# Scaling the one-hot rows of a product-key mixture on GpSimd instead of VectorE and ScalarE

## What was changed

Before, VectorE made two fifths of the scaled rows itself, in four instructions of 128 x 128 with comparison and scaling in one; for the others it compared four tokens at once into a raw buffer, and ScalarE scaled them, in four instructions. After, VectorE compares four tokens at once into the raw buffer for all spreads, and GpSimd scales four tokens in one multiplication of 128 x 512, with `g` broadcast along the row. ScalarE has no part in it. GpSimd's program follows `gate_steps()`; its row fetches are set between the multiplications, so a fetch that reuses a slot is issued after the multiplication of the following spread and no longer right after the dot product. The rings of buffers keep their sizes (three scaled, two raw).

```diff
@@ vector_program
                     jk, j_before = hot_j_ring.take(q0, ("spread", q0))
-                    ik, i_before = hot_i_ring.take(q0, ("spread", q0))
+                    rk, r_before = hot_raw_ring.take(q0, ("hot_i", q0))
                     w.wait_ge(*at("gij_copy", (q0 // P, 2)))
-                    for ev in i_before:
+                    for ev in r_before:
                         w.wait_ge(*at(*ev))
-                    if scale_here(q0):
-                        for j in range(4):
-                            last = e.tensor_scalar(hot_i_mem[:, ik, j, :], const("iota"), i_t[:, q + j:q + j + 1],
-                                                   g_t[:, q + j:q + j + 1], ALU.is_equal, ALU.mult)
-                        last.then_inc(*up("hot_i_v", q0))
-                    else:
-                        rk, r_before = hot_raw_ring.take(q0, ("hot_i_a", q0))
-                        for ev in r_before:
-                            w.wait_ge(*at(*ev))
-                        e.tensor_tensor(hot_raw_mem[:, rk], lanes, i_t[:, q:q + 4].unsqueeze(2).broadcast_to(wide),
-                                        ALU.is_equal).then_inc(*up("hot_raw", q0))
+                    e.tensor_tensor(hot_raw_mem[:, rk], lanes, i_t[:, q:q + 4].unsqueeze(2).broadcast_to(wide),
+                                    ALU.is_equal).then_inc(*up("hot_raw", q0))
@@ scalar_program
-                elif st_[0] == "spread" and st_[2] == 0 and not scale_here(st_[1]):
-                    q0 = st_[1]
-                    w.wait_ge(*at("hot_raw", q0))
-                    for j in range(4):
-                        q = q0 - FETCHED + j
-                        last = e.activation(hot_i_mem[:, hot_i_ring.of(q0), j, :], hot_raw_mem[:, hot_raw_ring.of(q0), j, :],
-                                            ACT.Copy, scale=g_t[:, q:q + 1])
-                    last.then_inc(*up("hot_i_a", q0))
@@ gpsimd_program
             w.wait_ge(*at("listed", 0))
-            for kind, table, used_by in (("u", ins["peer_u_rows"], "dot"), ("v", ins["peer_v"].rearrange("a p d -> (a p) d"), "acc")):
-                for s in range(HK):
-                    k, before = fetch_ring.take((kind, s), (used_by, s))
+            for _ in range(FETCH_SLOTS):
+                fetch_next()
+            met = early_dots()
+            for st_ in gate_steps():
+                if st_[0] == "spread" and st_[2] == 0:
+                    q0 = st_[1]
+                    q = q0 - FETCHED
+                    rk = hot_raw_ring.of(q0)
+                    ik, before = hot_i_ring.take(q0, ("spread", q0))
+                    w.wait_ge(*at("hot_raw", q0))
                     for ev in before:
                         w.wait_ge(*at(*ev))
-                    e.indirect_dma_start(fetch_mem[k], None, table, bass.IndirectOffsetOnAxis(expert_u[:, s:s + 1], 0)
-                                         ).then_inc(*up(f"fetch{k}_in", (kind, s), 16))
+                    w.wait_ge(*at("gij_copy", (q0 // P, 0)))
+                    e.tensor_tensor(hot_i_mem[:, ik], hot_raw_mem[:, rk],
+                                    g_t[:, q:q + 4].unsqueeze(2).broadcast_to([P, 4, P]), ALU.mult).then_inc(*up("hot_i", q0))
+                    if q0 - 4 in met:
+                        fetch_next()
+            while fetches:
+                fetch_next()
```

More of the change, by code:

```diff
@@ L545, in out_before @@
             return [("nsa_out", (c, 0) if j else (c - 1, 1))] if c or j else []
[L547 to L552, removed]
         def down_before(i):
@@ L894, in tensor_program @@
                     w.wait_ge(*at("hot_j", q0))
-                    w.wait_ge(*at(*scaled_by(q0)))
+                    w.wait_ge(*at("hot_i", q0))
                     for j in range(4):
@@ L2005, in gpsimd_program, with fetch_next @@
                             lambda k: cos_mem[:, k, :], ("hn", (kind, i)))
-            w.wait_ge(*at("listed", 0))
-            for kind, table, used_by in (("u", ins["peer_u_rows"], "dot"), ("v", ins["peer_v"].rearrange("a p d -> (a p) d"), "acc")):
-                for s in range(HK):
-                    k, before = fetch_ring.take((kind, s), (used_by, s))
+            fetches = [(kind, s) for kind in "uv" for s in range(HK)]
+            def fetch_next():
+                kind, s = fetches.pop(0)
+                table = ins["peer_u_rows"] if kind == "u" else ins["peer_v"].rearrange("a p d -> (a p) d")
+                k, before = fetch_ring.take((kind, s), ("dot" if kind == "u" else "acc", s))
+                for ev in before:
+                    w.wait_ge(*at(*ev))
+                e.indirect_dma_start(fetch_mem[k], None, table, bass.IndirectOffsetOnAxis(expert_u[:, s:s + 1], 0)
+                                     ).then_inc(*up(f"fetch{k}_in", (kind, s), 16))
+            w.wait_ge(*at("listed", 0))
+            for _ in range(FETCH_SLOTS):
[8 more added lines that the diff above has]
+                    w.wait_ge(*at("hot_raw", q0))
                     for ev in before:
                         w.wait_ge(*at(*ev))
-                    e.indirect_dma_start(fetch_mem[k], None, table, bass.IndirectOffsetOnAxis(expert_u[:, s:s + 1], 0)
-                                         ).then_inc(*up(f"fetch{k}_in", (kind, s), 16))
+                    w.wait_ge(*at("gij_copy", (q0 // P, 0)))
[5 more added lines that the diff above has]
+                fetch_next()
             w.wait_ge(*at("res", ("down", NKEYS - EG, DC - 1)))
```

## The computation

```python
fv, fpos = lax.top_k(cand, PEER_TOPK)
eidx = jnp.take_along_axis(cidx, fpos, axis=-1).reshape(C, PEER_HEADS * PEER_TOPK)
g = jax.nn.softmax(fv, axis=-1).reshape(C, PEER_HEADS * PEER_TOPK)
u = u_tab[eidx]
a = jax.nn.gelu(jnp.einsum('ted,td->te', u, hb).astype(jnp.float32), approximate=False)
coef = (g * a).astype(hb.dtype)
vv = v_tab[eidx]
return jnp.einsum('te,ted->td', coef, vv)
```

## Baseline

| | before |
|---|---|
| median of 3 runs | 3064.54 us (3062.89 to 3067.2) |
| profiled execution, its own time | 3068.33 us |
| its span | 3066.5 us |
| TensorE busy | 2666.6 us (87%) |
| VectorE busy | 2007.6 us (65%) |
| ScalarE busy | 1081.2 us (35%) |
| GpSimd busy | 424.2 us (14%) |
| mean granted TensorE clock | 0.931 |

### Profiler output for the unedited kernel

The page is one execution under the profiler, slowest core; times in us unless marked ns, Lnnn a source line. Parts: engine busy times, 40 slices in busy tenths (PEclk is TensorE's granted clock), DMA queues, the critical chain, the costliest instruction groups (busy, mean ns, idle before and its releaser), DMA issues.

```text
span 3066.5 us, 35260 instructions
## 1 busy us (share of the span) xinstructions
PE 2666.6 (87%) x13041; PEld 2262.1 (74%) x13041; DVE 2007.6 (65%) x4213; ACT 1081.2 (35%) x2238; POOL 424.2 (14%) x326
## 2 busy tenths in 40 slices
PE   4897669858777899999999999999998989688887
PEld 3554357758777899999999998888886788444445
DVE  5665468898889799999998775444433412555453
ACT  3434323326455333333334333222222212143342
POOL 0110000000122222234444330000000000100000
PEclk8999779979889999999999999999999977699999
DMA  6220162235578999989987662233332212000001
GB/s 223 89 77 0 43 225 83 90 108 195 179 250 293 321 314 319 313 304 308 315 307 282 237 227 93 90 97 98 95 97 74 77 57 88 0 14 14 7 21 41
DMA packets 174683, 464.96 MB, mean 152 GB/s; under 512 B 14512, under 2 KB 77488, under 8 KB 172592
## 3 DMA queue, kind: packets, MB, share of 16 engines
q1 hardware_dynamic: 122096, 284.43, 28.4%
q0 software_dynamic: 36864, 134.23, 12.2%
q10 hardware_dynamic: 15552, 44.05, 3.9%
HBM read 425.95 MB, written 36.70 MB: 151 GB/s over the span
## 4 chain that ended last, share of the span: by engine, by line
PE 68%; DVE 22%; ACT 4%; issue 3%; DMA 3%; SPq 0%; ACTq 0%; DVEq 0%
PE banks L692 56%; PE banks L806 3%; DVE weights_r L1080 2%; DVE small L1217 2%; DVE act_f L1328 2%; PE banks L735 1%; PE banks L1030 1%; DVE root_mem L1323 1%; DMA ring_mem<-in_ada_w 1%; PE banks L967 1%; DVE arena L1403 1%; PE banks L897 1%; DVE arena L1414 1%; ACT arena L1666 1%; DVE arena_r L1080 1%
## 5 line engine op out<-in xcount | busy, mean ns | idle before, releaser
L692 PE MATMUL banks<-act_r,weights_r 128*128 128x512 f32 (+1 forms) x6384 | 1363.7, 373 | 102.0 <-DVE weights_r L1080 62.4
L692 PEld LDWEIGHTS banks<-act_r,weights_r 128*128 128x128 f32 x6384 | 1188.3, 194 | 255.2 <-issue 69.6
L1080 DVE TENSOR_TENSOR weights_r<-ring_mem,weights_r 128x512 fp32r<-128x512 f32 x581 | 383.3, 702 | 393.0 <-ACT weights_r L1628 392.7
L692 PE MATMUL banks<-arena_r 128*128 128x384 f32 x3072 | 550.1, 337 | 16.4 <-DVE arena_r L1080 16.4
L692 PEld LDWEIGHTS banks<-arena_r 128*128 128x128 f32 x3072 | 535.9, 189 | 25.4 <-DVE arena_r L1080 22.5
L1628 ACT ACTIVATE weights_r<-ring_mem 128x512 fp32r<-128x512 f32 x581 | 331.3, 620 | 328.3 <-PE banks L692 300.5
L1666 ACT ACTIVATE arena<-banks 128x512 f32<-128x512 f32 (+4 forms) x266 | 139.2, 534 | 262.6 <-PE banks L692 148.1
L1628 ACT ACTIVATE arena_r<-arena 128x512 fp32r<-128x512 f32 x272 | 150.9, 619 | 211.2 <-PE banks L692 209.4
L1080 DVE TENSOR_TENSOR arena_r<-arena,arena_r 128x512 fp32r<-128x512 f32 x272 | 182.3, 727 | 19.2 <-ACT arena_r L1628 16.3
L1467 DVE SCALAR_TENSOR_TENSOR res<-banks,mod,res 128x384 f32<-128x384 f32 x256 | 144.1, 611 | 68.2 <-PE banks L692 68.2
L1217 DVE TENSOR_REDUCE small<-banks 128x1 f32<-128x128 f32 (+3 forms) x176 | 84.5, 486 | 139.5 <-PE banks L1031 109.7
(11 more groups left out here) (204 smaller groups left out, 2863.3 us busy)
## 6 DMA issues: line engine op xcount, KB each, us to landing
ring_mem<-in_peer_u SPq DMA_DIRECT2D x128, 512.0 KB, 6.2
arena<-in_peer_v SPq DMA_DIRECT2D x128, 512.0 KB, 5.2
ring_mem<-in_a_w_in SPq DMA_DIRECT2D x64, 512.0 KB, 3.6
ring_mem<-in_ada_w SPq DMA_DIRECT2D x48, 512.0 KB, 4.7
gates_scratch<-arena ACTq DMA_DIRECT2D x12, 2048.0 KB, 7.2
arena<-gates_scratch SPq DMA_DIRECT2D x32, 768.0 KB, 11.5
gelus_scratch<-arena ACTq DMA_DIRECT2D x48, 192.0 KB, 1.9
sq_mem<-gelus_scratch ACTq DMA_DIRECT2D x48, 192.0 KB, 6.0
```

Of the source, the lines that this page charges most:

```text
L692: last = e.matmul(out_, a, b, start=start and n == 0, stop=stop and n == len(pairs) - 1)
L1080: last = e.tensor_tensor(lo, src[:, piece], hi.bitcast(F32), ALU.subtract)
```

## Timing with the edit

Slower: a run takes 0.98% more time than it did.

The changed kernel takes 3096.46 us, median of 4 runs (3091.2 to 3096.96), against 3065.39 us before: 31 us more, a ratio of 1.0098 with a 95% interval of 1.0081 to 1.0116. The profiled execution after is the shortest of the four (3091.2 us, span 3089.4 us).

What follows compares the result with a forecast made beforehand. VectorE was taken to bound the spreads: 97 us of holds less 20 us shed is 77 us, less 15 us swallowed by idle time leaves about 62 us. Forecast 3127 us, 8 times in 10 between 3095 and 3155 us.

Steps and rivals of the forecast that it cites:

- VectorE sets the pace among the spreads, and what it loses there reaches the end: Spreads: VectorE, busy 276 of 320 us, is the limit; time lost or won reaches the end undiminished.
- A GpSimd multiplication holds up a VectorE instruction that reads two inputs from SBUF: Spreads: comparisons, dot products and low halves read two SBUF inputs, so nearly every one of 96 multiplications delays VectorE.
- A multiplication costs VectorE 1.0 us, so 97 us: Spreads: 96 GpSimd multiplications at 1.0 us each add 97 us to VectorE.
- VectorE's 20 us saved by comparing four tokens at once: Spreads: 38 spreads scaled in place cost VectorE 46.4 us, as single comparisons 26 us, so 20 us go.
- VectorE's idle time swallows 15 us; ScalarE's scaling goes too, but ScalarE isn't the limit: Spreads: of VectorE's 44 us idle, 15 us may absorb holds, mainly in the first block; ScalarE's relief counts nothing.
- GpSimd's work falling into VectorE's idle moments, with a gain: Spreads: multiplications fall mostly into VectorE's idle time and single-input moments; time ends near 3052 us; chance of faster 0.08.

## Afterwards

### Why the prediction was half right

The main cause of the measured 31 us is that nearly every one of the 96 new GpSimd multiplications (94 of them) holds up one VectorE instruction, for 0.84 us in the mean, 79 us in all, in a stretch where VectorE is the slowest engine; the 20 us of VectorE work that the change saved and 29 us of VectorE's idle time pay for part of it. With the multiplication taken off GpSimd and done by ScalarE, all else left as changed, the kernel took 3071.1 us instead of 3096.46, and no VectorE instruction was held; with a multiplication for nobody put back on GpSimd it took 3113.14 us.

- *VectorE sets the pace among the spreads, and what it loses there reaches the end.* Right. In the changed kernel it is busy 336 of 350 us there; the last spread product starts 29.8 us later and the next block of the model 27.2 us later.
- *A GpSimd multiplication holds up a VectorE instruction that reads two inputs from SBUF.* Right. In the changed kernel dot products went from 1.21 to 2.06 us, pairs of low halves from 1.28 to 2.13 us. With a GpSimd fill of 0.96 us at the same place of each spread, which writes SBUF and doesn't read it, they stayed at 1.22 us and at 0.69 us for one low half, and the kernel took 3072.54 us. The Trainium skill ("SBUF — State Buffer", "Who interferes with whom") draws the line just there, between a GpSimd instruction that reads SBUF and one that only writes it; the two runs agree.
- *A multiplication costs VectorE 1.0 us, so 97 us.* The first step that failed, by its size: 0.82 us for each of the 96, so 79 us, 18 us less. The 1.0 us was read from one pair of low halves, beside a multiplication that itself took 1.67 us. Other places of the same trace show prices from 0.5 to 1.1 us, so 1.0 was near the upper end: an addition took 1.25 us instead of 0.69 beside a multiplication of 1.27 us (0.56 us more), and sixteen low halves took 1.42 to 1.47 us instead of 0.69 beside multiplications of 1.29 us (0.73 to 0.78 us more). Why the price differs from place to place wasn't tried.
- *VectorE's 20 us saved by comparing four tokens at once.* Right as busy time, 46.4 and 39.6 us having become 65.6, but not worth 20 us by itself: with ScalarE scaling all spreads VectorE had the same saving, and the kernel took 3071.1 us against 3064.14 before, because VectorE's waits for ScalarE's high halves rose from 48.5 to 65.7 us.
- *VectorE's idle time swallows 15 us; ScalarE's scaling goes too, but ScalarE isn't the limit.* The second step that failed, and by most in proportion: 29 us were swallowed, two thirds of the idle time there. Before the change ScalarE spent 74 us on scaling and VectorE waited 48.5 us for its high halves, 19.5 us after. With ScalarE kept as busy as before, in the changed kernel, VectorE waited 43.8 us, so 24 of the 29 us are ScalarE's relief, which the prediction put at nothing. In time that relief is worth 12 to 13 us (3108.54 us without it), since a VectorE that waits is held less often. The other 5 us may be VectorE coming later and finding the high halves ready; that was not tested by itself.

In sum, 79 less 20 less 29 us is 30, where 97 less 20 less 15 was forecast as 62: the mechanism was right, and two terms of the sum, 18 and 14 us off to the same side, made the slowdown half as large as forecast. The measured 3096.46 us lies at the low end of the range given, 3095 to 3155.

*GpSimd's work falling into VectorE's idle moments, with a gain,* was the way to the other side. It didn't come: in the changed kernel VectorE is hardly ever idle there (13.6 of 350 us), so nearly every multiplication meets an instruction.

Two places of the trace of the kernel before bear on the price and on the kind of instruction that pays it (start us, duration us, engine, line):

```profile
1958.41 1.29 POOL L2026 TENSOR_TENSOR arena<-arena 128x512 f32<-128x512 f32 x1 [20.42 <-ACT arena L1905]
1958.83 1.42 DVE L1080 TENSOR_TENSOR arena_r<-arena,arena_r 128x512 fp32r<-128x512 f32 x1 [1.15 <-ACT arena_r L1628]
...
2652.34 1.27 POOL L1989 TENSOR_TENSOR root_mem<-arena,consts 128x512 f32<-128x512 f32 x1 [9.99 <-DVE arena L1172]
2652.42 0.69 DVE L1168 TENSOR_TENSOR root_mem<-banks,consts 128x512 f32<-128x512 f32 x1 [0.22 <-PE banks L740]
```

The first pair is one of the sixteen low halves. In the second, VectorE's instruction has one input in SBUF and the other in "banks", which is PSUM, the memory that TensorE writes: it began 0.08 us into the multiplication and took 0.69 us, where its median is 0.68. So not every VectorE instruction pays.

### What to carry to other kernels

Before elementwise work is moved to GpSimd, look at what VectorE runs beside it: if VectorE is the slow engine there and its instructions read two SBUF inputs, a GpSimd multiplication that reads SBUF is paid by VectorE, here at 0.82 us for one of 128 x 512, and the move only pays if it takes more than that off VectorE. The price of a hold is read from the places of the old trace where the two engines meet, and from all of them, since they differ (0.5 to 1.1 us here). The net is had only after asking which waits of the held engine shrink, and a helper that was not the limit (ScalarE here) can own most of them. Waits are compared between windows that end equally far behind the work; a fixed window cuts off the slower kernel.

### What the runs showed that was not expected

- The holds are very regular in the changed kernel: one VectorE instruction for each of 94 multiplications, nearly always the one behind the comparison of `j`, and some 0.84 us each whether it is a comparison of 0.68 us or a dot product of 1.22 us.
- GpSimd's own record overstates what it takes from VectorE: the multiplications last 1.38 us in the mean, since the first 0.5 us of the usual 1.42 us run beside the VectorE comparison that got there first and isn't delayed.
- GpSimd's instructions that issue the row fetches went from about 1.05 to 1.60 us in the spreads. VectorE shows no wait for a fetched row there, so this cost nothing that the profile shows.
